# Differential attention loop: the ratio of the two sums is multiplied on ScalarE, and the join of the two halves follows the next unit's second maximum

### What is the reference?

```python
def diff_attend(q1, q2, k1, k2, v, lam):
    scale = DIFF_QK_DIM ** -0.5
    s1 = jnp.einsum('bqhd,bkhd->bhqk', q1, k1).astype(jnp.float32) * scale
    s2 = jnp.einsum('bqhd,bkhd->bhqk', q2, k2).astype(jnp.float32) * scale
    p = jax.nn.softmax(s1, axis=-1) - lam * jax.nn.softmax(s2, axis=-1)
    return jnp.einsum('bhqk,bkhd->bqhd', p.astype(v.dtype), v)
```

### What does the change do?

ScalarE gets two new one-column multiplications for each unit: `df_share` multiplies the first sum by the scalar, and `df_ratio` multiplies that product by the reciprocal. On VectorE `df_over` keeps only the reciprocal, in the place of the old join; the one-column product leaves VectorE, and the large join moves behind the next unit's second maximum, with a wait for ScalarE's ratio.

```diff
@@ -2256,6 +2256,16 @@
                     act(p[:, 0:n], PB.get_pair(("S", u, half))[:, 0:n], ACT.Exp, bias=s[:, half:half + 1],
                         accum_out=total).then_inc(*done(PB.free(("S", u, half)), ("e", u, half)))
 
+                def df_share(u):
+                    s, at = S["ST"].get(u), 2 * u[3] + u[4]
+                    eng.wait_ge(scalar_step, done.count)
+                    act(s[:, 5:6], S["RS"].get(df_okey(u))[:, at:at + 1], scale=LAM[l][:, 4:5]).then_inc(*done())
+
+                def df_ratio(u):
+                    s = S["ST"].get(u)
+                    eng.wait_ge(*after(("over", u)))
+                    act(s[:, 4:5], s[:, 3:4], scale=s[:, 5:6]).then_inc(*done(("ratio", u)))
+
                 def df_down(u):
                     n = 6 if u[0] == "d" else 2
                     pt = S["PT"].take(u)
@@ -2296,6 +2306,10 @@
                         branch_high(3, [1], [0])
                     if i < len(us):
                         df_exp(us[i], 0)
+                    if 1 <= i <= len(us):
+                        df_ratio(us[i - 1])
+                    if i < len(us):
+                        df_share(us[i])
                     if DF_LAG <= i < len(us) + DF_LAG:
                         df_down(us[i - DF_LAG])
                     if i < len(us):
@@ -3030,14 +3044,15 @@
                     eng.wait_ge(*after(("out", key)))
                     eng.tensor_reduce(s[:, half:half + 1], PB.get_pair(key)[:, 0:T + CT if u[0] == "d" else CT], AX, MAX, negate=True).then_inc(*done(("nb", u, half)))
 
+                def df_over(u):
+                    s = S["ST"].get(u)
+                    eng.wait_ge(*after(("e", u, 1)))
+                    eng.reciprocal(s[:, 3:4], s[:, 2:3]).then_inc(*done(("over", u)))
+
                 def df_join(u):
                     n = T + CT if u[0] == "d" else CT
-                    s, at = S["ST"].get(u), 2 * u[3] + u[4]
-                    eng.wait_ge(*after(("e", u, 1)))
-                    eng.reciprocal(s[:, 3:4], s[:, 2:3]).then_inc(*done())
-                    eng.wait_ge(vector_step, done.count)
-                    stt(s[:, 4:5], s[:, 3:4], S["RS"].get(df_okey(u))[:, at:at + 1], LAM[l][:, 4:5], MUL, MUL).then_inc(*done())
-                    eng.wait_ge(vector_step, done.count)
+                    s = S["ST"].get(u)
+                    eng.wait_ge(*after(("ratio", u)))
                     p, q = S["PR"].get((u, 0))[:, 0:n], S["PR"].get((u, 1))[:, 0:n]
                     stt(p, q, s[:, 4:5], p, MUL, ADD).then_inc(*done(("p", u), S["ST"].free(u), S["PR"].free((u, 1))))
 
@@ -3080,10 +3095,7 @@
                     if i < len(us):
                         df_top(us[i], 0)
                     if 1 <= i <= len(us):
-                        u = us[i - 1]
-                        df_join(u)
-                        if df_ends(u):
-                            shares(df_okey(u), S, [])
+                        df_over(us[i - 1])
                     for (j, side), n in df_post_at(l).items():
                         if n and i == n + j and side <= both:
                             df_post(j, side)
@@ -3091,6 +3103,11 @@
                             df_gain(j, side)
                     if i < len(us):
                         df_top(us[i], 1)
+                    if 1 <= i <= len(us):
+                        u = us[i - 1]
+                        df_join(u)
+                        if df_ends(u):
+                            shares(df_okey(u), S, [])
                     if DF_LAG + 1 < i and df_ends(us[i - DF_LAG - 2]):
                         u = us[i - DF_LAG - 2]
                         c = int(u[0] == "dc")
```

### What did one profiled run look like?

How to read it: one execution, slowest core, us unless ns; L and a number is a source line. 1 busy time by engine, 2 the same in 40 slices (tenths; PEclk the granted TensorE clock), 3 DMA queues, 4 the chain that set the end, 5 groups by cost and what they waited for, 6 DMA issues and landing times.

```text
span 3014.9 us, 40098 instructions
## 1 busy us (share of the span) xinstructions
PE 2821.8 (94%) x16212; PEld 2099.0 (70%) x16212; DVE 1422.9 (47%) x2150; ACT 1127.0 (37%) x1917; POOL 238.3 (8%) x229
## 2 busy tenths in 40 slices
PE   7999979989999879999999799999999999799998
PEld 5657844537658744447877578888888787578886
DVE  6665532337666323244545763333334654753444
ACT  4664431124654411135233652222222542643332
POOL 0011020000011100001001010000001111000001
PEclk9999989999999989999999899999999999899999
DMA  4011249981002269983425112233220234222220
GB/s 156 29 43 68 88 175 418 417 356 52 28 29 100 113 254 419 418 354 140 145 99 162 33 72 112 112 120 132 112 84 24 82 120 128 82 84 98 98 98 28
DMA packets 67909, 428.28 MB, mean 142 GB/s; under 512 B 7968, under 2 KB 8352, under 8 KB 20368
## 3 DMA queue, kind: packets, MB, share of 16 engines
q1 hardware_dynamic: 62144, 407.96, 35.4%
q0 software_dynamic: 4432, 15.67, 1.6%
q10 hardware_dynamic: 1152, 2.10, 0.2%
HBM read 416.78 MB, written 8.91 MB: 141 GB/s over the span
## 4 chain that ended last, share of the span: by engine, by line
PE 81%; DVE 7%; ACT 4%; DMA 3%; issue 2%; POOL 2%; SPq 0%; DVEq 0%; ACTq 0%; POOLq 0%
PE banks L854 78%; PE banks L855 3%; ACT arena L1685 3%; DVE arena L2376 3%; DMA weight<-in_w_up 2%; POOL arena L3184 2%; DVE arena L3031 1%; DVE weight_part L2480 1%; ACT weight_part L1685 0%; DVE arena L2665 0%; DVE arena L2663 0%; DMA block_tokens_high<-df_stage 0%; DVE x L2376 0%; DMA weight<-in_ada_w 0%; POOL block_tokens_low L3198 0%
## 5 line engine op out<-in xcount | busy, mean ns | idle before, releaser
L1685 ACT ACTIVATE arena<-banks 128x512 f32<-128x512 f32 (+3 forms) x510 | 279.3, 550 | 876.5 <-PE banks L854 767.5
L854 PE MATMUL banks<-weight,arena 128*64 128x512 f32 (+4 forms) x2136 | 428.9, 573 | 19.1 <-ACT arena L1685 8.5
L854 PE MATMUL banks<-hidden,weight_part 128*128 128x512 f32 (+1 forms) x2304 | 446.8, 355 | 0.0
L854 PEld LDWEIGHTS banks<-hidden,weight_part 128*128 128x128 f32 x2304 | 381.1, 189 | 70.4 <-issue 3.8
L854 PE MATMUL banks<-tokens_high,weight_part 128*128 128x512 f32 (+1 forms) x1536 | 409.6, 358 | 10.0 <-ACT tokens_high L1685 10.0
L2480 DVE TENSOR_TENSOR weight_part<-weight,weight_part 128x2048 fp32r<-128x2048 f32 x124 | 285.6, 2306 | 199.7 <-ACT weight_part L1685 199.6
L1685 ACT ACTIVATE weight_part<-weight 128x2048 fp32r<-128x2048 f32 x124 | 236.4, 1908 | 361.2 <-PE banks L854 336.4
L854 PEld LDWEIGHTS banks<-weight,arena 128*64 128x64 f32 (+2 forms) x2136 | 150.8, 136 | 253.2 <-issue 231.5
L854 PEld LDWEIGHTS banks<-tokens_high,weight_part 128*128 128x128 f32 x1536 | 274.4, 191 | 62.6 <-DVE arena L2376 16.0
L3184 POOL TENSOR_TENSOR arena<-arena 128x512 f32<-128x512 f32 (+1 forms) x89 | 115.9, 1302 | 1978.0 <-ACT arena L1685 1711.4
L854 PE MATMUL banks<-tokens_low,weight_part 128*128 128x512 f32 (+1 forms) x768 | 264.7, 354 | 0.0
(11 more groups left out here) (216 smaller groups left out, 3886.4 us busy)
## 6 DMA issues: line engine op xcount, KB each, us to landing
weight<-in_w_gate SPq DMA_DIRECT2D x64, 1024.0 KB, 13.7
weight<-in_w_up SPq DMA_DIRECT2D x64, 1024.0 KB, 8.1
weight<-in_w_down SPq DMA_DIRECT2D x64, 1024.0 KB, 11.1
weight<-in_w_ff SPq DMA_DIRECT2D x64, 1024.0 KB, 4.8
weight<-in_ada_w SPq DMA_DIRECT2D x48, 1024.0 KB, 6.3
weight<-in_w_in SPq DMA_DIRECT2D x28, 1024.0 KB, 5.9
weight<-in_w_o SPq DMA_DIRECT2D x8, 1024.0 KB, 4.8
weight<-in_w_mem_kv SPq DMA_DIRECT2D x8, 1024.0 KB, 4.9
```

The costliest lines, as they stand in the source:

```text
L854: mm = lambda o, a, b, first=True, last=True: eng.matmul(o, a, b, start=first, stop=last, skip_group_check=True)
L1685: act = lambda o, i, f=ACT.Copy, **k: eng.activation(o, i, f, **k)
```

### How fast was the old version?

| what | before |
|---|---|
| median of 3 executions | 3021.49 us (3018.26 to 3021.59) |
| the profiled execution's own time | 3016.69 us |
| its span in the profile | 3014.9 us, 40098 instructions |
| TensorE matmuls (PE) | 2821.8 us busy, 94% of the span |
| VectorE (DVE) | 1422.9 us, 47%, 2150 instructions |
| ScalarE (ACT) | 1127.0 us, 37%, 1917 instructions |
| GpSimd (POOL) | 238.3 us, 8% |
| mean granted TensorE clock | 0.974 of full speed |
| chain that ended last, by engine | PE 81%, DVE 7%, ACT 4%, DMA 3%, issue 2%, POOL 2% |

### What did the forecast say?

VectorE was taken as fullest before; afterwards the later join's loop over TensorE and VectorE limits a unit to 3.35 to 3.45 us instead of 3.50. Saving 2 to 6 of 3021 us gave 3017 us, range 3008 to 3025.

### Faster or slower?

The kernel needs nearly the same time, 0.16% more.

The changed kernel takes 3024.07 us, the median of 12 executions (3019.51 to 3026.44); the kernel before took 3019.60 us beside it (12 executions, 3013.81 to 3021.59). The ratio is 1.0016, 95% interval 1.0009 to 1.0024: slower by 0.16%; the medians differ by 4.5 us.

A forecast was written before the change was run, and what follows sets the result against it.

The forecast's parts named there:

- a gain of 2 to 6 us: Whole kernel: 0.05 to 0.15 us saved on each of 32 wide units, a little on eight narrow ones, of 3021 us.
- about 0.4 us a unit, which the idle time can hold: ScalarE: two added one-column operations, priced by the 0.19 us accumulator read, fit into 17.4 us of idle before its exponentials.
- a loop of turn, score 1, second maximum and join: TensorE and VectorE, steady loop: 0.57 and 0.59, 0.95 and 1.02 us, plus about 0.2 of hand-overs: 3.3 us a unit.
- 3.35 to 3.45 with the values: Steady unit: every second unit the values precede the next score, adding some 0.1 to 0.2 us; before, a unit took 3.50.
- the fullest engine: VectorE, steady loop: maxima, join and one-column product fill 3.14 of 3.50 us a unit, before the reciprocal is counted.
- 0.3 us a unit could be taken from it: VectorE: removing the 0.22 us product and the wait around it saves perhaps 0.3 us a unit, at most 12 us.
- The forecast's way to the slow side: ScalarE operations in series, copy awaiting the later turn: 3.65 us a unit, 3028 us; slower by over 0.2% had chance 0.13.

### Why was the prediction wrong?

The measured 3024.07 us lies in the forecast range of 3008 to 3025 us, at its slow end, but the sign is wrong: a gain of 2 to 6 us was expected, and the kernel lost 4.5. A result within 0.2% of the kernel before had been given a chance of 0.53.

**The main cause.** Two one-column multiplications on ScalarE, 0.61 us a unit, stand between its first exponential and the copy behind it. The copy frees the banks that the next turn needs, and the next unit's second score stands behind that turn, so the path to it grows. They use up what the moved join gains. With the join moved and the product left on VectorE the kernel took 3011.98 us, 0.9971 of the kernel before; with two idle products on ScalarE added to that, which nobody waits for, it was 1.0013 (0.0003 to 0.0022 above), and the changed kernel itself 1.0016. Two units at the full clock take 7.08 us before, 6.47 with the join alone moved, and 6.91 in the changed kernel and with the idle products alike; with the idle products the turn waits for the copy (0.62 us).

**The step that failed.** The prediction charged ScalarE "about 0.4 us a unit, which the idle time can hold", priced by the 0.19 us read of the accumulator. The two operations take 0.61 us, 0.29 to 0.30 each, and the idle time did not hold them: ScalarE's idle time lay ahead of its first exponential, the operations behind it, where it runs without a gap up to the second exponential. That idle time was an average over the unit; what counted was the slack in the one place. The Trainium skill, page "ScalarE: Activation LUTs", section "What ACT_TABLE_LOAD costs", has 186 ns and 0.833 ns a column for an activation with immediate operands, and some 93 ns more for each one-column operand read by pointer: an estimate of about 280 ns for one column, by that page. The trace agrees, with 289 ns.

**The second step that failed.** The prediction saw that the later join closes a loop of turn, score 1, second maximum and join, and summed it with durations at the full clock: 3.3 us a unit, 3.35 to 3.45 with the values. At the full clock that was about right: with the join moved and ScalarE's operations away a unit took 3.24 us, over TensorE and VectorE alone. That the changed kernel's 3.46 lies so near the forecast is luck, since there the path runs over ScalarE. But the first units of each loop run while TensorE is granted about half its clock (0.60 to 0.65 on the mean), and there the turn takes 1.54 us in place of 0.82, the score 0.99 in place of 0.59, and the loop 4.16 us. The kernel before took 3.40 us in the same place, since two maxima stood between its join and the next need of TensorE. That made units 1 to 5 slower by 2.1 us in each of the two layers. When TensorE was given idle work in its waits there, the clock stayed at full and these units took 13.1 us, not 16.5 and 17.0; the changed kernel then fell to 3015.90 us, by 8.2, while the kernel before gained only 3.6 from the same. The Trainium skill, page "TensorE: Matmul & The Clock Gate", section "What's actually happening", puts it so: "the default state is throttled, and activity releases the throttle." The trace agrees, with 0.60 without the idle work and 1.00 with it.

So the sum came out the other way. Steady units gained what was forecast, 7.08 to 6.91 us for two, or 0.085 us a unit within the forecast 0.05 to 0.15 (which started from 7.00, one pair of units); in the profiles the middles of the two loops gained 3.6 and 1.2 us. The starts took back 2.1 us in each layer, and the ends of the loops, with their exits, 3.8 us in layer 0 and 2.4 in layer 1. With TensorE kept busy at the starts the changed kernel and the one before measured alike, 0.9989 and 0.9988 of the kernel before as it was, each to within 0.001. So the loss beyond zero goes with TensorE's clock, and for the most part with the half clock at the starts, where the changed kernel's profiles differ by 7.2 us; the missing gain is ScalarE's.

**What was right.** That VectorE was the fullest engine before and that 0.3 us a unit could be taken from it: moving the join alone gained 0.30 us a unit at the full clock, though it kept the product on VectorE: the gain came from the place of the join. The forecast's way to the slow side, ratio, share, copy and second exponential one behind the other on ScalarE, was in the main the mechanism, with the next turn waiting for the copy. It was priced at 0.3 us a unit and 3028 us; against the join alone moved it measured 0.22 us a unit, and 3024.07 us.

**What stays open.** Why the granted clock is lower at the ends of the loops after the change (0.83 for 1.00 over the last units of layer 0, 0.68 for 0.84 in layer 1) was read from single profiles and isolated by no run. With the idle products in place of the real ones the last units of layer 0 stayed at 1.00 and took 8.33 us, not 10.16, while those of layer 1 were as slow as in the changed kernel (9.21 us at 0.69): so in layer 0 the wait for the ratio may have a part. With the join alone moved, nearly all of the gain lay in layer 0 (in the profiles 7.5 us there, 0.2 in layer 1), and 4.1 us of it in units 14 to 18, where the clock was also higher (0.89 for 0.72); how far the one made the other was not tried. By the medians the kernel with the idle products was 1.1 us slower than the one before and the changed kernel 4.5, so up to 3.4 us of the loss is not assigned to the two operations' place. The run with the join back in its old place and the product on ScalarE (1.0024) also moved the ratio ahead of the first exponential, so its loss is not that of the changed kernel's two operations alone.

### What carries over to other kernels?

Idle time of an engine is room for more work only at the place in its stream where the work would stand: before small operations are moved to a less busy engine, list what stands behind them in its order, and whether a ring of engines passes through. Price a ring that goes over TensorE at both clocks, since a loop's first passes, with TensorE waiting, may run at the lower one; an order that keeps two other instructions between a result and TensorE's need of it stands that better. A change made of two parts is worth timing in parts: here the move of the join was worth 8.5 us, and the move of the product took 12 and more away, though the clock had a part in both.

### What did the runs show of the hardware that was not expected?

A one-column multiplication on ScalarE took 0.29 us, more than the 0.22 us that the same product, with two factors at once, took on VectorE. Thirteen products in each of the two loops, which nobody reads, made the whole kernel faster by 3.6 us before the change and by 8.2 us after it: the granted clock of the first units of layer 1 was 1.00 with them and 0.65 and 0.60 without. After the change the first units account for 7.2 us of that in the profiles; before it they account for 1.5 us, and 2.5 more lie in the middle of layer 0, where the clock was higher too (0.91 for 0.72).
